# Diagonal blocks transposed on chip, constants loaded earlier, and inverse roots by Ln and Exp, in an eight-core decoder layer

### What is the reference?

```python
def rms_norm(x, g, eps=1e-6):
    return x * rsqrt(mean(x * x, -1) + eps) * g

x += 0.5 * swiglu_ffn(rms(x))                       # first FFN
p  = rms(x) @ w_in                                  # projection: RWKV | FoX q, k, v, forget | gates
# RWKV-7 branch, per head, S is 64 x 64:
kk = k * k_k;  kk = kk / max(sqrt(sum(kk * kk)), 1e-12)
def step(S, inp):
    r_t, w_t, k_t, v_t, kk_t, a_t = inp
    sa = S @ (-kk_t)
    S  = S * w_t + outer(sa, kk_t * a_t) + outer(v_t, k_t)
    return S, S @ r_t
yA = group_norm(y) * ... + bonus;  yA = yA * g
# FoX branch: softmax attention with q = rms(q), k = rms(k) and a cumulated log forget term;
# the new tokens also attend to 2048 cached rows
yB = fox(q, k, v, logf, cache)
x += (sig(gA) * (yA @ w_o_a) + sig(gB) * (yB @ w_o_b)) @ w_out
x += 0.5 * swiglu_ffn(rms(x))                       # second FFN
```

### What does the change do?

It has three parts. The 32x32 diagonal blocks are packed by ScalarE into one tile, turned to one block a partition by a VectorE transpose of 32x32 squares, and turned back by four more, with ScalarE copying one of the results into the zeroed 128x128 inverses; only the 8x8 blocks of the new tokens still go through memory, behind the others. The constants of the mixing are loaded during the projection into tiles that live through the kernel. The Sqrt and reciprocal of all inverse roots, except that of the last stage, become Ln and Exp with a scale of -0.5 on ScalarE. The weights of the steps in the woven order change with it. Left out below: declarations of semaphores and a wait count.

```diff
@@ -267,7 +267,7 @@
         sem = lambda n: sems(n + tag)
-        self.rooted, self.inverted, self.scaled, self.high = sem("n_rooted"), sem("n_inverted"), sem("n_scaled"), sem("n_high")
+        self.logged, self.scaled, self.high = sem("n_logged"), sem("n_scaled"), sem("n_high")
         self.low_done = [sem("n_low_even"), sem("n_low_odd")]
@@ -281,8 +281,9 @@
         self.ring.wait(act, self.t)
-        root = self.nc.scalar.activation(halves(self.rs), self.ring.wide(self.t), ACT.Sqrt, scale=1.0 / D, bias=self.C["eps"])
-        self.ring.read(root, self.t)
+        self.nc.scalar.activation(halves(self.rs), self.ring.wide(self.t), ACT.Ln, scale=1.0 / D, bias=self.C["eps"]).then_inc(self.logged, 1)
+        act.wait_ge(self.logged, 1)
+        self.ring.read(self.nc.scalar.activation(self.rs, self.rs, ACT.Exp, scale=-0.5), self.t)
         for k in range(DK):
@@ -290,8 +291,6 @@
         self.ring.was_read(dve, self.t)
-        nc.vector.reciprocal(self.rs, self.rs).then_inc(self.inverted, 1)
-        dve.wait_ge(self.inverted, 1)
         for k in range(DK):
@@ -829,6 +829,8 @@
                         sp.dma_start(dst[:], a[name]).then_inc(loaded, 16)
+                    for name in ("ident", "c_m", "c_f"):
+                        sp.dma_start(B[name], a[name]).then_inc(B["consts_in"], 16)
             for f in range(FT):
@@ -922,7 +924,6 @@
                     k = pw[:, FK0 + n]
-                    link(nc.vector.reciprocal(roots[:, n % 2], roots[:, n % 2]))
                     nc.vector.scalar_tensor_tensor(k, k, par("kn"), roots[:, n % 2], ALU.mult, ALU.mult).then_inc(k_normed, 1)
@@ -946,8 +947,7 @@
                     link(nc.vector.tensor_scalar(gq[:], par("qn"), float(DH) ** -0.5, None, ALU.mult))
-                    freed(dve, ("qss", None))
-                    link(nc.vector.reciprocal(nroots[:], nroots[:]))
+                    dve.wait_ge(q_rooted, 1)
                     nc.vector.scalar_tensor_tensor(q, pn[:, FQ0:FQ0 + FT, 1:NARX], gq[:], nroots[:], ALU.mult, ALU.mult)
@@ -1047,9 +1046,9 @@
                         act.wait_ge(k_normed, n - 1)
-                    out(("fss", n), halves(roots[:, n % 2]), ring.wide(G["fss", n]), ACT.Sqrt, scale=1.0 / DH, bias=C["eps"])
+                    out(("fss", n), halves(roots[:, n % 2]), ring.wide(G["fss", n]), ACT.Ln, scale=1.0 / DH, bias=C["eps"])
                     freed(act, ("fss", n))
-                    act.nop().then_inc(rooted, 1)
+                    nc.scalar.activation(roots[:, n % 2], roots[:, n % 2], ACT.Exp, scale=-0.5).then_inc(rooted, 1)
                 if kind == "forget" and n == 0:
@@ -1060,8 +1059,10 @@
                 if kind == "qss":
-                    out(("qss", n), nroots[:], ring.flat(G["qss", n], FT * NAR).rearrange("p (f n) -> p f n", f=FT), ACT.Sqrt,
+                    out(("qss", n), nroots[:], ring.flat(G["qss", n], FT * NAR).rearrange("p (f n) -> p f n", f=FT), ACT.Ln,
                         scale=1.0 / DH, bias=C["eps"])
+                    freed(act, ("qss", n))
+                    nc.scalar.activation(nroots[:], nroots[:], ACT.Exp, scale=-0.5).then_inc(q_rooted, 1)
                 if kind == "lw_mix":
@@ -1075,7 +1076,9 @@
                     freed(act, ("kss", n))
-                    nc.scalar.activation(roots[:, n % 2], roots[:, n % 2], ACT.Sqrt).then_inc(rooted, 1)
+                    nc.scalar.activation(roots[:, n % 2], roots[:, n % 2], ACT.Ln).then_inc(k_logged, 1)
+                    act.wait_ge(k_logged, n + 1)
+                    nc.scalar.activation(roots[:, n % 2], roots[:, n % 2], ACT.Exp, scale=-0.5).then_inc(rooted, 1)
                 if kind == "own_mix":
@@ -1151,9 +1154,10 @@
         flat = self.exps[:].rearrange("p a b n -> p (a b n)")
-        self.inv_t, self.tmp = flat[:, 0:1024].rearrange("p (t s) -> p t s", t=BLOCK), flat[:, 1024:1024 + 256]
+        self.tmp, self.turned_x = flat[:, 0:256], flat[:, 1024:2048].rearrange("p (t h) -> p t h", t=BLOCK)
         after = B["cum"].rearrange("p f n -> p (f n)")
-        self.a, self.inv = (after[:, i * 1024:i * 1024 + 1024].rearrange("p (s t) -> p s t", s=BLOCK) for i in range(2))
+        self.a_turned, self.inv = after[:, 0:1024].rearrange("p (t s) -> p t s", t=BLOCK), after[:, 1024:2048].rearrange("p (s t) -> p s t", s=BLOCK)
+        self.a = self.a_turned.rearrange("p t s -> p s t")
         self.ar, self.bf, self.kf, self.v = B["kk"], B["kka"], B["pw"][:, K0:K0 + FT], B["pw"][:, V0:V0 + FT]
@@ -1163,6 +1167,7 @@
         self.xx, self.part_t = sb("xx", [P, 2, FT, NCH, 2 * BLOCK]), sb("part_t", [P, 2, FT, 2 * BLOCK])
+        self.blocks = self.xx[:].rearrange("p u f c t -> p (u f c t)")[:, 0:1024].rearrange("p (t u f c) -> p t u f c", t=BLOCK, u=2, f=FT)
         self.rs, self.us = sb("rs", [P, FT, 2, DH]), sb("us", [P, 512])
@@ -1172,13 +1177,15 @@
         self.rs_s, self.us_s = sb("rs_s", [NT, 512]), sb("us_s", [NT, 512])
-        self.spill_a, self.spill_y, self.spill_x, self.spill_s, self.spill_z = spill
+        self.spill_s, self.spill_z = spill
         sem = lambda n: sems("rw_" + n)
...
         self.mm, self.freed = sem("round_mm"), [sem(f"round_out{i}") for i in range(self.RING)]
-        self.a_out, self.a_in, self.inverted, self.y_out, self.zeroed, self.x_in = (
-            sem("a_out"), sem("a_in"), sem("inverted"), sem("y_out"), sem("zeroed"), sem("x_in"))
+        self.packed, self.turned, self.zeroed, self.x_turned, self.x_in, self.xx_in = (
+            sem("packed"), sem("turned"), sem("zeroed"), sem("x_turned"), sem("x_in"), sem("xx_in"))
+        self.as_out, self.as_in, self.inverted_s, self.xs_out, self.xs_in = (
+            sem("as_out"), sem("as_in"), sem("inverted_s"), sem("xs_out"), sem("xs_in"))
         self.join_mm, self.join_ev = sem("join_mm"), sem("join_out")
@@ -1359,30 +1366,31 @@
 
-    def sp_grams_out(self, sp, f):
-        for u in range(2):
-            self.wait_out(sp, ("n", f, u))
-            for i in range(self.BLOCKS):
-                rows = slice(i * BLOCK, i * BLOCK + BLOCK)
-                dst = self.spill_a[u, i, f].rearrange("c s t -> s c t")
-                sp.dma_start(dst, self.ntg[rows, u, f, :, rows]).then_inc(self.a_out, 16)
-
-    def sp_blocks_in(self, sp):
-        for u in range(2):
-            self.wait_out(sp, ("sg", 0, u))
-        sp.dma_start(self.spill_s.rearrange("h s t -> s h t"), self.gram_s[:, 0]).then_inc(self.a_out, 16)
-        sp.wait_ge(self.a_out, 16 * (2 * FT * self.BLOCKS + 1))
-        sp.dma_start(self.a, self.spill_a.rearrange("u i f c s t -> (u i f c) s t")).then_inc(self.a_in, 16)
-        sp.dma_start(self.a_s[:], self.spill_s).then_inc(self.a_in, 16)
-
-    def dve_inverse_in(self, dve):
+    @staticmethod
+    def block(i):
+        return slice(i * BLOCK, i * BLOCK + BLOCK)
+
+    def act_pack(self, act, f, u):
+
+        self.wait_out(act, ("n", f, u))
+        for i in range(self.BLOCKS):
+            rows = self.block(i)
+            dst = self.blocks[rows, :, u, f].rearrange("p t c -> p c t")
+            ins = self.nc.scalar.activation(dst, self.ntg[rows, u, f, :, rows], ACT.Copy)
+        ins.then_inc(self.packed, 1)
+
+    def dve_turn_in(self, dve):
 
         nc = self.nc
-        dve.wait_ge(self.a_in, 32)
-        for a, inv, n in ((self.a, self.inv, BLOCK), (self.a_s[:], self.inv_s[:], NT)):
-            self.chain(nc.vector.tensor_copy(inv, a))
-            diagonal = inv.rearrange("p s t -> p (s t)")[:, 0:n * n:n + 1]
-            self.chain(nc.vector.memset(diagonal, 1.0))
+        dve.wait_ge(self.packed, NH)
+        src = self.blocks.rearrange("p t u f c -> p (t u f c)")
+        nc.vector.transpose(self.a_turned.rearrange("p t s -> p (t s)"), src).then_inc(self.turned, 1)
+        dve.wait_ge(self.turned, 1)
+        self.identity_added(self.a, self.inv, BLOCK)
+
+    def identity_added(self, a, inv, n):
+        self.chain(self.nc.vector.tensor_copy(inv, a))
+        self.chain(self.nc.vector.memset(inv.rearrange("p s t -> p (s t)")[:, 0:n * n:n + 1], 1.0))
@@ -1396,47 +1404,61 @@
 
-    def dve_inverse_out(self, dve):
-
-        self.nc.vector.tensor_copy(self.inv_t, self.inv.rearrange("p s t -> p t s")).then_inc(self.inverted, 1)
+    def act_zero(self, act):
+
+        act.wait_ge(self.turned, 1)
+        zeros = lambda p, shape: self.M["low"][0:p, None, 0:shape[2]].broadcast_to(shape)
+        xx = self.xx[0:BLOCK, :, :, :, BLOCK:2 * BLOCK].rearrange("p u f c t -> p (u f) c t")
+        for f in range(NH):
+            self.nc.scalar.activation(xx[:, f], zeros(BLOCK, [BLOCK, NCH, BLOCK]), ACT.Copy, scale=0.0)
+        self.filled(act, ROUNDS[-1])
+        self.nc.scalar.activation(self.xt_flat, zeros(P, [P, NH * NCH, CH]), ACT.Copy, scale=0.0).then_inc(self.zeroed, 1)
+
+    def dve_turn_out(self, dve):
+
+        nc = self.nc
+        by_row = self.inv.rearrange("p s t -> p t s")
+        nc.vector.transpose(self.turned_x, by_row).then_inc(self.x_turned, 1)
+        dve.wait_ge(self.zeroed, 1)
```

(126 more changed lines are left out.)

### Where does the old version spend its time?

How to read it: one execution, slowest core, us unless ns; L and a number is a source line. 1 busy time by engine, 2 the same in 40 slices (tenths; PEclk the granted TensorE clock), 3 DMA queues, 4 the chain that set the end, 5 groups by cost and what they waited for, 6 DMA issues and landing times. The chain is left out here.

```text
span 1004.8 us, 15403 instructions; the slowest of 8 cores (978.3 to 1004.8 us)
## 1 busy us (share of the span) xinstructions
PE 856.8 (85%) x6526; PEld 752.3 (75%) x6526; DVE 573.3 (57%) x706; ACT 252.1 (25%) x374; POOL 276.9 (28%) x211
## 2 busy tenths in 40 slices
PE   1999999999999999597999757984289877879997
PEld 1999999999999999486899745862288744545554
DVE  6544354443554446746657754539232258769996
ACT  3210010110110102222323423350000054344543
POOL 0334321334224332271002430005103123224342
PEclk9999999999999999699899865985555578778888
DMA  8122322322232223332332011024402189858990
GB/s 253 63 86 85 103 87 92 98 77 81 96 106 89 91 74 105 98 92 80 102 105 69 8 40 56 12 70 135 111 1 80 47 273 339 290 194 286 304 318 23
DMA packets 47516, 118.56 MB, mean 118 GB/s; under 512 B 17992, under 2 KB 19016, under 8 KB 47448
## 3 DMA queue, kind: packets, MB, share of 16 engines
q1 hardware_dynamic: 44232, 108.10, 33.9%
q0 software_dynamic: 3072, 9.44, 3.2%
q10 hardware_dynamic: 144, 0.04, 0.0%
HBM read 115.11 MB, written 2.45 MB: 117 GB/s over the span
## 5 line engine op out<-in xcount | busy, mean ns | idle before, releaser
L242 PE MATMUL ring_f<-f_nh,wide_hi_f 128*128 128x260 f32 x704 | 200.1, 284 | 9.3 <-DVE f_nl L313 7.9
L244 PE MATMUL ring_f<-f_nh,wide_lo_f 128*128 128x260 f32 x704 | 199.9, 284 | 0.0
L243 PE MATMUL ring_f<-f_nl,wide_hi_f 128*128 128x260 f32 x704 | 199.4, 283 | 0.0
L228 DVE CAST wide_hi_f<-wide_raw 128x1024 fp32r<-128x1024 f32 (+1 forms) x68 | 47.2, 695 | 193.9 <-PE ring_f L244 193.9
L242 PEld LDWEIGHTS ring_f<-f_nh,wide_hi_f 128*128 128x128 f32 x704 | 133.6, 190 | 10.2 <-issue 8.6
L243 PEld LDWEIGHTS ring_f<-f_nl,wide_hi_f 128*128 128x128 f32 x704 | 133.5, 190 | 0.0
L244 PEld LDWEIGHTS ring_f<-f_nh,wide_lo_f 128*128 128x128 f32 x704 | 133.5, 190 | 0.0
L230 DVE TENSOR_TENSOR wide_lo_f<-wide_raw,wide_hi_f 128x1024 fp32r<-128x1024 f32 (+1 forms) x68 | 127.6, 1877 | 2.3
L1896 DVE TENSOR_TENSOR stream_lo<-stream_raw,stream_hi 128x1024 fp32r<-128x1024 f32 x61 | 100.3, 1671 | 24.9 <-PE e_bank L1903 14.1
L242 PE MATMUL ring_f<-f_hh,wide_hi_f 128*128 128x260 f32 x352 | 99.7, 283 | 1.1 <-POOL f_hl L446 1.1
L244 PE MATMUL ring_f<-f_hh,wide_lo_f 128*128 128x260 f32 x352 | 99.3, 282 | 0.0
(11 more groups left out here) (388 smaller groups left out, 1576.1 us busy)
## 6 DMA issues: line engine op xcount, KB each, us to landing
wide_raw<-in_up SPq DMA_DIRECT2D x44, 512.0 KB, 3.5
stream_raw<-in_up SPq DMA_DIRECT2D x35, 512.0 KB, 6.7
wide_raw<-in_w_in SPq DMA_DIRECT2D x27, 512.0 KB, 3.5
stream_raw<-in_down SPq DMA_DIRECT2D x21, 512.0 KB, 6.6
wide_raw<-in_down SPq DMA_DIRECT2D x16, 448.0 KB, 3.3
stream_raw<-in_w_gate SPq DMA_DIRECT2D x12, 512.0 KB, 10.9
stream_raw_early<-in_up SPq DMA_DIRECT2D x9, 512.0 KB, 7.1
wide_raw<-in_down SPq DMA_DIRECT2D x8, 512.0 KB, 3.6
```

The costliest lines, as they stand in the source:

```text
L228: self.nc.vector.tensor_copy(hi, raw).then_inc(self.rounded, 1)
L242: self.nc.tensor.matmul(out, wh, hi[:, k, c], start=k == 0, stop=False)
L243: self.nc.tensor.matmul(out, wh, lo[:, k, c], start=False, stop=False)
L244: return self.nc.tensor.matmul(out, wl, hi[:, k, c], start=False, stop=k == kn - 1)
```

### How fast was the old version?

| | us |
|---|---|
| median of 3 runs | 1003.97 (1003.91 to 1005.2) |
| profiled execution, its own time | 1006.63 |
| its span, slowest core (all cores 978.3 to 1004.8) | 1004.8 |
| TensorE matmul busy | 856.8 (85%) |
| TensorE weight load busy | 752.3 (75%) |
| VectorE busy | 573.3 (57%) |
| ScalarE busy | 252.1 (25%) |
| GpSimd busy | 276.9 (28%) |

### What did the forecast say?

It took a serial chain of first FFN, projection, mixing and second FFN as the bound, TensorE limiting the FFNs and latency between engines much of the rest; 28 us of net gains plus about 3 from the clock gave 973 us, range 961 to 987.

### Faster or slower?

The edit saved 1.1% of the run time.

| | before | after |
|---|---|---|
| median, us | 1004.59 (4 runs) | 994.52 (991.39 to 1001.02, 4 runs) |
| ratio after/before | | 0.9885, 95% interval 0.9846 to 0.9923 |
| profiled execution, its own time | 1006.63 | 1001.02 |
| spans of its cores | 978.3 to 1004.8 | 973.5 to 999.2 |

The change saves 10 us, where 31 were forecast. On a second chip the same pair gave 0.9825 (0.9804 to 0.9846).

A forecast was written before the change was run, and what follows sets the result against it.

The forecast's parts named there:

- 28 us of gains in several stretches: Whole kernel: 5.5 norms, 7 and 1 key loop, minus 4 table loads, 5.5 constants, 12 and 2 diagonal blocks, minus 1 packing.
- the price of packing the 32x32 diagonal blocks: Mixing: about 8 us of short ScalarE copies in a stage where that engine idles, counted as minus 1 us.
- 3 us from a clock that drops less often in shorter gaps: TensorE: about 3 us gained from a clock that drops less often in shorter gaps, added to the 28 us.
- the memory way into the elimination: Diagonal blocks, ahead of the elimination: 2 us saved from entering it earlier.
- The way back out of the elimination: Elimination end to joins: one transpose and four ScalarE copies, 5.2 us, replace 19.75 us of waiting for memory; 12 us saved.
- The new tokens' small inverse: Behind the elimination: VectorE's sample inverse, about 3 us, ahead of the first join eviction.
- the norms and the key loops: Inverse roots by Ln and Exp: 5.5 us saved in two norms, 7 in the second four key steps, 1 in the first.
- The risk that Ln and Exp reload the table: Six roots on the path lose 8 us if Ln followed by Exp reloads the table too; half deducted, 4 us.
- the constants: Opening of the mixing: VectorE's 8.45 us wait for constants shrinks to about 3 us of a barrier, 5.5 us saved.

### Why was the prediction wrong?

The forecast was 973 us, range 961 to 987, from 28 us of gains in several stretches and 3 us from a better clock; measured were 994.52 us against 1004.59. The step that failed is the price of packing the 32x32 diagonal blocks: 1 us in the sum, about 12 on the chip.

**The main cause: the packing copies, counted as 1 us of loss, cost about 12.** The prediction said that about 8 us of short ScalarE copies would run in a stage where that engine idles. They took 13.4 us in all, 419 ns each, though a zero fill of the same 32x128, in runs of 32 elements on both sides, takes 292 ns in the same kernel; the packs write with a stride of 128 bytes. And ScalarE idles there only on average: it works in order, and a block of eight packs stands ahead of an exponential of the FoX branch that VectorE, and then TensorE, wait for. The rounds of Gram products, up to the first elimination step, took 79.2 us instead of 71.3 (medians of the eight cores). The chain on core 6 of the changed kernel, from the timelines of ScalarE, VectorE and TensorE:

```profile
610.29 3.46 ACT L1379 ACTIVATE rw_xx<-rw_ntg 32x128 f32<-32x128 f32 x8
613.78 0.72 ACT L525 ACTIVATE fp_s<-fp_s,fp_nm 128x512 f32<-128x512 f32 x1
```

```profile
614.62 0.17 DVE L530 RECIPROCAL fp_rsum<-fp_rsum 128x1 f32<-128x1 f32 x1 [1.96 <-ACT fp_s L525]
```

```profile
615.37 0.66 PE L538 MATMUL m_bank<-t_ident,fp_s 128*128 128x128 f32 x4 [2.01 <-DVE fp_s L532]
616.71 1.60 PE L552 MATMUL m_bank<-fp_pt,fp_vt 128*64 128x64 f32 x16 [0.69 <-ACT fp_pt L545]
618.25 3.09 PE L1279 MATMUL m_bank<-t_x 64*128 64x128 f32 x16
```

The packs end at 613.75, the exponential starts at 613.78, and TensorE stands still for 2.01 us. The granted clock falls from 1.00 to 0.50 at 616.18, 0.8 us behind the end of that gap, and stays there until 640.07; the matmuls behind 616.18 take almost twice as long as in the kernel with the packs moved to GpSimd, here on its core 3:

```profile
615.99 0.66 PE L538 MATMUL m_bank<-t_ident,fp_s 128*128 128x128 f32 x4
617.33 0.97 PE L552 MATMUL m_bank<-fp_pt,fp_vt 128*64 128x64 f32 x16 [0.69 <-ACT fp_pt L545]
618.23 1.71 PE L1279 MATMUL m_bank<-t_x 64*128 64x128 f32 x16
```

The 0.69 us gap is there too, the 2.01 us gap is not, and the clock stays at 1.00. From the first of these matmuls to VectorE's last Gram eviction it is 40.3 us on the one core and 29.7 us on the other: of the 12.5 us between these two cores, 10.6 are lost behind the gap, while TensorE runs at a mean clock of 0.52 (1.2 GHz nearly throughout) where it has 1.00 (2.4 GHz) without packs in ScalarE's order. Of the 24 cores of three profiled executions with packs among ScalarE's round steps, 23 show the gap of 2.0 us and a fall of the clock within 2 us of its end; the last one has the clock at 0.50 already. None of the 40 cores of the other five executions has that gap. On three of the 23 the fall lasted 10 us, and their rounds took 73.1 us; where it lasted 20 to 24 us they took 78 to 80.

Moving the 32 copies to GpSimd, the rest of the kernel's work being the same, brought the stretch of rounds from 79.2 to 66.5 us, and the kernel to 982.22 us on a chip where the one before the change took 1008.47. That is a ratio of 0.974, where the change with its packs on ScalarE has 0.9885 on one chip and 0.9825 on another, so the place of the packs is worth 9 to 15 us of the whole. The on-chip turning alone, with the packs on ScalarE, made the kernel slower, by a ratio of 1.0053.

That the packs on ScalarE bring the loss is shown by moving them. That the gap is what lets the clock fall is only the likeliest reading, as falls of 7 to 10 us, and once of 55 us, also stand at about this place on 9 of the 40 cores without it. What brings those stays open.

**"3 us from a clock that drops less often in shorter gaps": the wrong sign.** Gaps ahead of the mixing and the joins did become shorter, but ahead of the joins the clock is 0.50 before and after, and in the rounds a new gap was followed by a new fall. The blocks spared the memory way into the elimination as well, for which 2 us were counted: 6.6 us were won there, from the last Gram eviction to the first elimination step (9.1 us before, 2.5 after), but the rounds ahead of it lost more.

**The way back out of the elimination: counted as 12 us saved, 7.9 were, less 1.8 in the elimination.** The four ScalarE copies of 1,024 elements, and the transpose, were priced by a row of 1.04 us that is a VectorE copy with a strided source. With the same stride of 128 bytes on the source a copy took 2.06 us on ScalarE, and the transpose of 128x1024 took 1.92 us; on the way in, dense on both sides, it took 1.22 us. So the path is 1.92 + 8.3 = 10.2 us, where 5.2 were expected. The new tokens' small inverse, counted with 3 us ahead of the first join eviction, ran beside these copies and cost almost nothing: VectorE ended it at 697.0 us on core 6, when TensorE's first join pass ended too. And the way through memory had been 18.2 us in the median of the cores, not the 20.3 of the one core that was read. The elimination now also contains work of the FoX branch, as it begins sooner relative to it: a wait of 1.33 us for an exponential and two short VectorE operations.

```profile
659.97 0.16 DVE L530 RECIPROCAL fp_rsum<-fp_rsum 128x1 f32<-128x1 f32 x1 [1.33 <-ACT fp_s L525]
660.16 0.48 DVE L532 TENSOR_SCALAR fp_s<-fp_s,fp_rsum 128x512 f32<-128x512 f32 x1
```

**The joins and the chain, 76.4 us before and 80.5 after, were not foreseen.** In the profile of the kernel before, five of the cores ran part of this stretch at a clock above 0.50 and took 71 to 77 us; the three with 1.2 GHz throughout took 81 us then too. With the early constants alone and with the roots alone the stretch takes 80.0 and 80.4 us, without any change to it, and with the packs on GpSimd three cores with a clock above 0.50 took 76 to 77 us. So the 4 us go with the clock in this stretch and not with new work in it. Whether chance or the shift in time decides which cores get the faster clock, one profiled execution of each kernel can't tell, and this part stays open.

**Near in size: the roots and the constants, the roots by luck.** For the norms and the key loops 13.5 us of savings less 4 for table loads were forecast, 9.5 in all; 8.8 were measured, 4.8 ahead of the second norm's first product and 4.0 behind. The risk that Ln and Exp reload the table came true at every pair, while only half of its price of 8 us was deducted. With all of it 5.5 us would have been left, so the savings had been sized some 3 us too low, and the two errors cancelled. Part of it is in the second norm: there Ln, load and Exp end at 415.63 us on core 6, while VectorE splits weights until 415.44, so the load is hardly on the path; the old reciprocal stood behind these splits, 3.39 us on it. The Trainium skill, "ScalarE: Activation LUTs", section "Table sets: the hidden batching unit", says that one set holds both exp and ln, so that Ln and then Exp need one load. By that rule the pairs in the key loop would have had no load between them; this trace shows one of 1.28 us in each, so here the measurement decides. The Trainium skill, "ScalarE: Activation LUTs", section "What ACT_TABLE_LOAD costs", gives about 1283 ns for the load itself, and the trace agrees, with a mean of 1283 ns. For the constants 5.5 us were forecast, with 3 us of a barrier left over, and 7.0 found, with 1.4 left; with them loaded early and nothing else changed the kernel took 0.9936 of its time before.

### What carries over to other kernels?

An engine that is idle half of a stage is not free for new work: what counts is what stands behind the new work in its order, and who waits for that. Behind a TensorE gap of 2 us some 10 were lost here to a lower clock, so put helper copies on an engine with nothing in its order that TensorE needs, and size a copy by a row of the same engine and the same strides, not only of the same shape. Try the parts of a change one at a time: here two of three were gains (ratios 0.9936 and 0.9909, together 0.9845), and the third was a loss (1.0053) until its packs moved to another engine, when all three together came to 0.974.

### What did the runs show of the hardware?

- The granted clock fell to 0.50 within 2 us of the end of a TensorE gap of 2.0 us, on 23 cores of three executions, and came back 10 to 24 us later (on one core 44). In the kernel with the packs on GpSimd, with a gap of 0.69 us alone at that place, it stayed at 1.00 on seven cores of eight. It also fell there without such a gap: on three cores of eight of the kernel before, for 7 to 10 us, on four with the early constants alone, on one with the packs on GpSimd, and on one with the packs behind all the rounds.
- On ScalarE a copy of 32x1024 float32 with a source stride of 128 bytes took 2.06 us, and a zero fill of 32x1024 in dense runs took 1.04 us in the kernel before; of 32x128, 0.42 us with a strided destination against 0.29 us. VectorE's copy of 1,024 float32 a partition took 1.04 us from a strided source and 0.68 us dense. Its transpose of as many took 1.22 us dense, 1.92 us from a source with a stride of 128 bytes, and 2.04 us on 32 partitions into a destination with a stride of 256 bytes.
- A pack of 32x128 took GpSimd 0.41 us (13.0 us for all 32), as much as ScalarE, and VectorE's work beside it took no longer that could be seen: 33.72 us busy in the rounds, against 33.95 with the packs on ScalarE.
